# Moving first-tile subtractions to GpSimd and reordering ScalarE work in a fused streaming-trunk kernel

## The diff under test

Four edits. GpSimd subtracts chunks 0 and 2 of the first expert tile, one before the first gather and one behind it; VectorE keeps chunks 1 and 3 and takes the second tile's chunk 0 earlier. One state product on TensorE and its copy on ScalarE go behind the first tile, and ScalarE's first rounding for the second tile goes ahead of the routing exponentials. In mixing's second block the sigmoids go ahead of the roundings they followed. VectorE, not GpSimd, subtracts the last chunk of w_out.

```diff
 # GpSimd
-            for c in range(5, 8):
+            for c in range(5, 7):
                 low(W_OUT + c, out_slot(c))
 ...
+            def low_first(c):
+                pool.wait_ge(chunk_hi[c], 1)
+                tt(moe_hl[c][1], moe_raw[c], moe_hl[c][0].bitcast(F32), ALU.subtract).then_inc(chunk_lo[c], 1)
+
+            low_first(0)
             pool.wait_ge(route_ready, 1)
             pool.wait_ge(t_out, 16 * J)
             gather_rows(ids[:, 0:1])
+            low_first(2)
             pool.wait_ge(xT_full, 1)
             gather_rows(ids[:, 1:2])
 # ScalarE
-            def gate(n, m):
-                if not (isinstance(n, int) and n == 0 and m == 0):
+            def gate(n, m, ahead=True):
+                if ahead and not (isinstance(n, int) and n == 0 and m == 0):
                     high_mix(n, m + 3)
                 act.wait_ge(mix_full, n * 4 + (m + 1))
 ...
             for m in range(2):
-                gate(1, m)
+                gate(1, m, ahead=False)
+                high_mix(1, m + 3)
 ...
             turned_rows(1)
+            high_chunk(0, 1)
             act.wait_ge(gaps_ready, 1)
             act.activation(t4, t4, ACT.Exp).then_inc(routing_exps, 1)
             act.activation(dv, dv, ACT.Exp).then_inc(routing_exps, 1)
             act.activation(warm, eps, ACT.Sigmoid)
-            state_out(KEPT[-1])
-            high_chunk(0, 1)
             gate(0)
             high_chunk(1, 1)
             turned_rows(2)
+            state_out(KEPT[-1])
 # TensorE
             turn_rows(1)
-            prompt_state(2, 1)
 ...
             gate_up(0)
             turn_rows(2)
+            prompt_state(2, 1)
             turn_hidden(0)
 # VectorE
             for u in range(J):
                 add_x2(u, 0)
+            dve.wait_ge(lo_done, W_OUT + 7)
+            low(W_OUT + 7, out_slot(7))
             dve.wait_ge(x2_squares, J)
 ...
             extra_tiles()
-            low_chunk(0, 0)
+            low_chunk(1, 0)
             rest_of_rows(1)
-            low_chunk(1, 0)
-            low_chunk(2, 0)
             low_chunk(3, 0)
+            low_chunk(0, 1)
             choice_weights()
             gate(0)
-            low_chunk(0, 1)
             extra_places()
```

## The computation

```python
merged = sigmoid(g_a) * (lru_y @ w_pa) + sigmoid(g_b) * (m_y @ w_pb)   # "mixing"
x = x + merged @ w_out
t = rmsnorm(x, g_ffn)
gl = t @ w_group + b_group            # choose 1 group of 4, then 2 experts of 4 in it
...
for e in range(16):                   # every token goes to 2 of 16 experts
    hid = silu(t @ w_gate[e]) * (t @ w_up[e])
    out = out + combine[:, e:e + 1] * (hid @ w_down[e])
y = rmsnorm(x + out, g_final)
```

## Baseline

| what | us |
|---|---|
| time, median of 3 runs (988.29 to 989.58) | 989.42 |
| profiled execution: its own time | 986.35 |
| its span in the trace | 984.6 |
| busy: PE, VectorE (DVE), ScalarE (ACT), GpSimd (POOL) | 952.8, 672.8, 531.2, 275.0 |
| GpSimd subtraction of 128x1024 (L778), mean | 2.474 |
| VectorE subtraction of 128x2048 (L2235), mean | 2.288 |
| VectorE, routing from the logits to the first gather's ids | 630.30 to 640.42 |
| VectorE, tile bookkeeping (`extra_tiles`) | 640.57 to 644.40 |
| VectorE, first chunk's subtraction behind it | 644.43 to 646.72 |
| VectorE, rest of the first rows (L2361) | 647.33 to 648.55 |

### One profiled run, no edit

How to read it: one execution, slowest core, us unless ns; L and a number is a source line. 1 busy time by engine, 2 the same in 40 slices (tenths; PEclk the granted TensorE clock), 3 DMA queues, 4 the chain that set the end, 5 groups by cost and what they waited for, 6 DMA issues and landing times.

```text
span 984.6 us, 16671 instructions
## 1 busy us (share of the span) xinstructions
PE 952.8 (97%) x5934; PEld 841.0 (85%) x5934; DVE 672.8 (68%) x871; ACT 531.2 (54%) x608; POOL 275.0 (28%) x188
## 2 busy tenths in 40 slices
PE   7999999999999999999999999999899999999986
PEld 5998899889989978999999977778788888888874
DVE  6497788679769876511111123599999998998966
ACT  6647364544826563222222234657687887778743
POOL 3214334222323412343333342024111010110161
PEclk9999999999999999999999999999999999999999
DMA  8654052232314220333333388479999999999987
GB/s 261 237 160 112 23 151 65 69 107 55 99 30 141 64 87 22 97 88 91 90 90 88 94 258 329 159 282 308 411 415 413 414 414 414 415 413 413 389 217 185
DMA packets 146792, 201.07 MB, mean 204 GB/s; under 512 B 13640, under 2 KB 89822, under 8 KB 146628
## 3 DMA queue, kind: packets, MB, share of 16 engines
q1 hardware_dynamic: 138538, 173.17, 50.5%
q0 software_dynamic: 4656, 16.21, 5.5%
q10 hardware_dynamic: 3562, 11.23, 3.0%
HBM read 176.62 MB, written 23.97 MB: 204 GB/s over the span
## 4 chain that ended last, share of the span: by engine, by line
PE 78%; DVE 9%; issue 4%; ACT 3%; SPq 2%; DMA 2%; DVEq 1%; POOL 0%; ACTq 0%; POOLq 0%
PE PJ L518 64%; PE NM L1523 2%; DVE MEM_R L2235 2%; PE MS L1496 2%; PE PJ L1453 1%; PE MS L1730 1%; DVE MEM L1962 1%; PE PJ L1550 1%; SPq L685 1%; DVE MEM L2066 1%; DMA RAW_VG<-in_w_in_dram 1%; PE PJ L1375 1%; PE NM L1665 1%; PE MS L1516 1%; PE NM L1769 1%
## 5 line engine op out<-in xcount | busy, mean ns | idle before, releaser
L518 PE MATMUL PJ<-MEM_R 128*128 128x272 f32 (+2 forms) x4800 | 773.9, 321 | 8.3 <-DVE MEM_R L2361 2.8
L518 PEld LDWEIGHTS PJ<-MEM_R 128*128 128x128 f32 x4800 | 691.8, 189 | 71.0 <-issue 8.7
L778 POOL TENSOR_TENSOR MEM_R<-RAW,MEM_R 128x1024 fp32r<-128x1024 f32 x75 | 185.0, 2474 | 337.7 <-ACT MEM_R L930 337.7
L2235 DVE TENSOR_TENSOR MEM_R<-CHUNK,MEM_R 128x2048 fp32r<-128x2048 f32 x100 | 225.3, 2288 | 16.8 <-ACT MEM_R L1224 16.6
L1224 ACT CAST MEM_R<-CHUNK 128x2048 fp32r<-128x2048 f32 x100 | 189.3, 1912 | 29.2 <-DMA CHUNK<-in_w_up_dram 12.8
L930 ACT CAST MEM_R<-RAW 128x1024 fp32r<-128x1024 f32 x78 | 81.4, 1048 | 140.9 <-DMA RAW<-in_w_pb_dram 40.7
L2135 DVE TENSOR_TENSOR MERGED<-PJ,MEM 128x544 f32<-128x544 f32 x14 | 10.1, 724 | 121.1 <-PE PJ L518 120.6
L862 POOL COPY MEM<-MEM 128x1 uint32 (+1 forms) x16 | 21.5, 1346 | 224.2 <-PE MS L1730 224.2
L1962 DVE SCALAR_TENSOR_TENSOR MEM<-MEM 128x548 f32<-128x548 f32 x72 | 56.8, 789 | 9.1 <-DVE MEM L1962 1.9
L857 POOL DMA_INDIRECT MEM<-t_rows,MEM x18 | 20.5, 1141 | 28.4 <-POOL MEM L862 13.4
L1010 ACT COPY MEM<-PJ 128x272 f32<-128x272 f32 x24 | 9.0, 376 | 32.7 <-PE PJ L518 32.7
(11 more groups left out here) (356 smaller groups left out, 925.1 us busy)
## 6 DMA issues: line engine op xcount, KB each, us to landing
CHUNK<-in_w_gate_dram SPq DMA_DIRECT2D x34, 1024.0 KB, 11.2
CHUNK<-in_w_up_dram SPq DMA_DIRECT2D x34, 1024.0 KB, 11.9
CHUNK<-in_w_down_dram SPq DMA_DIRECT2D x34, 1024.0 KB, 11.5
RAW<-in_w_in_dram SPq DMA_DIRECT2D x54, 512.0 KB, 3.7
expert_rows<-MEM ACTq DMA_DIRECT2D x15, 512.0 KB, 6.0
expert_rows<-MEM SPq DMA_DIRECT2D x10, 512.0 KB
kept_rows<-MEM SPq DMA_DIRECT2D x4, 1024.0 KB
RAW<-in_w_pa_dram SPq DMA_DIRECT2D x8, 512.0 KB, 3.7
```

The lines of the kernel that those rows point to most:

```text
L518: ins = pe.matmul(out, w(a), x(b), start=first and n == 0, stop=last and n == 2)
L778: tt(lo, raw[slot], hi.bitcast(F32), ALU.subtract).then_inc(lo_done, 1)
L2235: tt(moe_hl[c][1], moe_raw[c], moe_hl[c][0].bitcast(F32), ALU.subtract).then_inc(chunk_lo[c], 1)
```

## On the chip

Slower: a run takes 0.86% more time than it did.

The changed kernel takes 995.79 us (median of 5 runs, 995.14 to 998.12) against 988.29 us before (median of 5, 986.11 to 989.58). The ratio is 1.0086, 95% interval 1.0068 to 1.0105: slower by 0.7 to 1.1%.

A forecast was written before the change was run, and what follows sets the result against it. TensorE bounds mixing and the expert tiles, VectorE the path between; 4.8 + 4.3 us of holds less 1.4 and 0.7 gained makes 7 us slower, taken as 6.5: 996 us, 990 to 1000 for 8 times in 10.

The forecast's parts named there:

- That GpSimd would hold VectorE: VectorE stands still while GpSimd subtracts; a cast taking 0.44 us alone took 2.61 us beside a subtraction.
- the way by which the change would have been faster: Routing's small operations not held up, subtractions fill idle time: about 985 us; chance of faster by over 0.2%: 0.14.
- the first hold: GpSimd's first subtraction, starting mid routing chain at about 632.5, makes routing end about 4.8 us later.
- the second hold: GpSimd's second subtraction, behind the first gather inside the tile bookkeeping, delays the first rows by another 4.3 us.
- The two gains: TensorE's sigmoid wait in mixing shrinks about 1.4 us; its wait for the last w_out chunk, on VectorE, about 0.7.
- The sum of 7 us: Whole change: 4.8 + 4.3 - 1.4 - 0.7 = 7 us slower, before anything won back.
- What would be won back: While second and third tiles wait for VectorE, some of the 7 us may return, so 6.5 was taken.
- That the state product would be neutral: The state product on TensorE moves out of idle time into idle time, with no term in the sum.

## Looking back

### Why the prediction was right

**The main cause.** The change is slower, 995.79 us against 988.29 (ratio 1.0086, 1.0068 to 1.0105), because GpSimd's two new subtractions stop VectorE in the two chains of small operations on which TensorE waits. With only the two subtractions taken back to VectorE, and all other edits left in, the kernel took 985.22 us, 0.998 of before; with only the two subtractions moved to GpSimd in the old kernel it took 997.9 us, 1.0122 of before. The new order on ScalarE and the later state product, the strongest rival, stood unchanged in the first of these runs and were absent from the second. VectorE's changed order is not it either: with that order kept and GpSimd clearing in place of subtracting, it took 988.03 us, 0.9997 of before.

**That GpSimd would hold VectorE.** Right. It was read from a cast in mixing that took 2.61 us beside a GpSimd subtraction and 0.44 us alone. In the changed kernel an operation on 128x20 in the routing took 4.44 us, until GpSimd's 4.54 us subtraction ended, where it takes 0.18 us; so the way by which the change would have been faster, with the routing's small operations not held up, did not come. The Trainium skill, "SBUF — State Buffer", section "SBUF: two separate sides", says that VectorE and GpSimd share a pair of ports as an exclusive lock for a whole instruction, taken by VectorE operations with two SBUF inputs against GpSimd operations that read SBUF. The traces agree: with GpSimd clearing (writing only), two-input operations of the routing took 0.18 us beside it. In that run a TENSOR_SCALAR with one input was still held for 1.60 us; the Trainium skill, "SBUF — State Buffer", section "Who interferes with whom", counts such operations among those that can take both ports, so this agrees too.

The prediction's words, that VectorE stands still while GpSimd subtracts, were too wide, and the trace before already showed it:

```profile
416.65 2.40 POOL L778 TENSOR_TENSOR MEM_R<-RAW,MEM_R 128x1024 fp32r<-128x1024 f32 x1 [5.68 <-ACT MEM_R L930]
417.47 0.72 DVE L2135 TENSOR_TENSOR MERGED<-PJ,MEM 128x544 f32<-128x544 f32 x1 [4.36 <-PE PJ L518]
418.23 1.40 DVE L2157 TENSOR_TENSOR MERGED<-MERGED,MERGED 128x544 f32<-128x544 f32 x1
```

The operation that reads one of its inputs from TensorE's result (PJ) ran inside the subtraction in 0.72 us, and all 14 of its kind took 0.72 or 0.73 us, most of them inside a subtraction. The one behind it, with both inputs in SBUF, ended only 0.58 us after the subtraction did, 1.40 us after its own start. In the two chains the prediction held all the same, since the operations that were caught there had both inputs in SBUF.

**The size of the first hold: 4.8 us predicted.** Too long by 0.9. From the logits to the gather's issue VectorE needed 14.35 us after (628.25 to 642.60) and 10.46 before (630.30 to 640.76): 3.9 us more. The prediction took 4.8 us for the subtraction from two of half the size, and all of it as delay. The subtraction took 4.54, and the held operation lost 4.26. Some of that came back: before, VectorE waited 0.99 us for a product of TensorE later in the chain, and this wait is gone, while smaller ones grew. With this subtraction alone left on GpSimd the kernel took 989.19 us, 0.38% more than with neither.

**The size of the second hold: 4.3 us predicted.** Right: from the gather's issue to the first tile 12.17 us (642.60 to 654.77) against 7.85 (640.76 to 648.61), 4.3 more. The prediction had the bookkeeping end 4.9 us later and allowed for time that VectorE had to spare before the first rows; the three operations lost 5.02 us, and VectorE had waited 0.60 us there before. With this subtraction alone on GpSimd it took 988.91 us, 0.39% more than with neither.

**The two gains: 1.4 and 0.7 us predicted.** Right within what can be measured. Mixing's second block starts its branch products 1.84 us earlier, the last w_out chunk's product gains another 0.88 (1.84 to 2.72). At the logits 0.67 of that is gone again: the eight small products that VectorE waits for there took 1.89 us where they took 1.23 (granted clock 0.50, 0.81 before), and VectorE's own work ahead, which had waited 1.32 us for the store of the rows before, ended only 0.16 us earlier, so either alone would have cost most of it. Taken together, the edits without the two subtractions bring 0.2% (0.05 to 0.35), 2 us.

**The step that was left out: TensorE's clock.** The sum of 7 us treated TensorE's wait as a plain delay. After 5.98 us of waiting the first tile started at a granted clock of 0.50 (1.2 GHz) and its 48 products took 13.73 us; before, with 0.63 us of waiting and the clock at 1.00, they took 11.18. That is 2.55 us more, and the shift grows from +6.16 at the tile's start to +8.71 at the second tile. Not all of it is due to the holds: with both chunks back on VectorE and the other edits kept the tile took 12.78 us, with the two subtractions alone added to the old kernel 12.72. The page before could not show this, because its digit for the clock means 90% or more; its trace could, since there the low clock already fell into the second tile (granted 0.67 and 0.64 in its first 5 us) and the fourth (0.50 in its first 3 us). The second tile's first 24 products, then the fourth tile's 48, each before and after (the first line is from the list of the chain that ended last, the others from timelines):

```profile
663.03 7.38 PE PJ L518 x24
671.74 5.75 PE L518 MATMUL PJ<-MEM_R 128*128 128x512 f32 x24 [0.20 <-DVE MEM_R L2370]
...
704.96 12.72 PE L518 MATMUL PJ<-MEM_R 128*128 128x512 f32 x48 [0.47 <-DVE MEM_R L2361]
713.28 13.53 PE L518 MATMUL PJ<-MEM_R 128*128 128x512 f32 x48
```

**What would be won back.** The prediction took 0.5 us off its sum for waits of the second and third tile for VectorE. The shift does fall, from +8.71 at the second tile to +7.08 at the third, but by the clock and not by a wait: the second tile's first 24 products took 7.38 us before and 5.75 after, at a granted clock of 1.00. It is +8.32 at the fourth tile and +9.4 at the span's end. TensorE waited longer for VectorE ahead of the fourth tile (3.34 us against 2.11), which came with the other edits (3.69 us with them alone, 2.12 with the two subtractions alone), and the fourth tile itself took 13.53 us against 12.72.

**The number.** That the time came out at 996 us, as forecast, is in part luck. The first hold was taken 0.9 us too long, and the slower first tile was missing. And the forecast added 6.5 us to 989.42, the median of three runs known then; the medians of five differ by 7.5 us, from a lower start of 988.29.

**That the state product would be neutral.** The change moves one state product on TensorE from ahead of the first tile to behind it, which the prediction took as out of idle time into idle time. The gap between the first two tiles bears this out: it stayed at 3.24 us, with TensorE's wait in it down from 1.65 to 0.20. Whether the first tile's clock suffers from it is not settled. With the product put back ahead of the first tile the ratio was 1.0073 (1.0052 to 1.0094), which holds the changed kernel's 1.0086; the tile took 13.14 us instead of 13.73.

### What to carry to other kernels

Idle time on GpSimd is not free while VectorE runs a chain of small operations with two SBUF inputs: one long GpSimd instruction that reads SBUF stops the chain for about its length. Here a subtraction of 128x2048, 4.5 us long, cost the chain 4.1 to 5.0 us. Put such work beside VectorE operations that the trace shows running at their usual length next to it, as those did here that read one input from TensorE's results, or where VectorE waits. And look at the granted clock behind a wait of TensorE: the same 48 products cost from 11.2 to 13.9 us in these runs.

### What the runs showed of the hardware that was not expected

- The wait just ahead does not by itself tell the first tile's clock. After 4.8 to 6.1 us of waiting its 48 products took 12.72 to 13.73 us, in four runs. After 2.36 us of waiting they took 11.22 us with chunk 0 alone on GpSimd (granted clock 1.00 in the tile's first 2.87 us), 12.78 us with both chunks on VectorE (0.64 in its first 3 us), though TensorE had been busy for 5.3 to 5.7 us ahead in both, and 13.92 us with GpSimd clearing. What decides it is open.
- A finished chunk releases the next load of its buffer. With chunk 0 cleared, some 10 us earlier than by VectorE, that load ran beside the gather, whose rows TensorE turned 7.04 us after the issue instead of 4.87. That the load is the reason is argued, not tried.
- Writing alone holds VectorE too, for some operations: a TENSOR_SCALAR on 128x10 took 1.60 us beside a GpSimd clearing, 0.17 us otherwise.
- A hold can be longer than the subtraction's record: right behind the gather the three small operations lost 5.02 us in the changed kernel beside a subtraction of 4.56 us, and the held one began before the subtraction's recorded start. Why is not shown.
